# Reordering the work of the q, k, v stage of a two-layer transformer block: combination of expert outputs, norms and transposes ahead of the projections, four x and y buffers

**Profiler page.** How to read it: one execution, slowest core, us unless ns; L and a number is a source line. 1 busy time by engine, 2 the same in 40 slices (tenths; PEclk the granted TensorE clock), 3 DMA queues, 4 the chain that set the end, 5 groups by cost and what they waited for, 6 DMA issues and landing times. The chain is left out here.

```text
span 2424.9 us, 36631 instructions; the slowest of 8 cores (2361.4 to 2424.9 us)
## 1 busy us (share of the span) xinstructions
PE 1661.9 (69%) x11104; PEld 932.3 (38%) x11104; DVE 865.8 (36%) x1536; ACT 826.8 (34%) x1357; POOL 669.6 (28%) x627
## 2 busy tenths in 40 slices
PE   2666889898961678868533655798888617999900
PEld 2332555555531334434212544454444313555400
DVE  1102444444347122212112777323233271333258
ACT  2312444444310222212113333365546302333333
POOL 2021100111100434323136453021111105554277
PEclk9766998999965799988776887697778658999955
DMA  9888577777760699999978441799997105879788
GB/s 178 150 147 139 101 144 142 137 136 125 124 140 23 127 198 207 203 202 206 211 204 235 152 150 62 152 146 124 153 142 152 66 19 186 278 244 313 308 274 298
DMA packets 118017, 405.97 MB, mean 167 GB/s; under 512 B 34762, under 2 KB 36554, under 8 KB 107728
## 3 DMA queue, kind: packets, MB, share of 16 engines
q0 software_dynamic: 73200, 252.47, 56.1%
q1 hardware_dynamic: 44640, 151.16, 17.9%
HBM read 785.66 MB, written 145.29 MB: 384 GB/s over the span
## 5 line engine op out<-in xcount | busy, mean ns | idle before, releaser
L1129 PE MATMUL ps<-pc_wall,pcv_hTv 128*128 x1568 | 401.0, 403 | 91.8 <-DMA pc_wall<-wgu,pc_lidx 90.0
L1129 PEld LDWEIGHTS ps<-pc_wall,pcv_hTv 128*128 128x128 bf16 x1568 | 156.6, 102 | 278.1 <-issue 152.4
L1067 POOL DMA_INDIRECT pc_ring<-h2d,pc_gid x98 | 98.3, 1004 | 394.8 <-PE ps L1138 300.7
L1129 PE MATMUL ps<-pc_wall,pcv_AT 128*128 x784 | 189.4, 385 | 25.4 <-DVE pcv_AT L1244 20.7
L1847 ACT ACTIVATE pe_PT<-ps 128x512 bf16<-128x512 f32 x312 | 163.5, 604 | 117.9 <-PE ps L1741 117.1
L1205 ACT ACTIVATE pcv_hTv<-ps 128x1024 bf16<-128x1024 bf16 x98 | 100.3, 1023 | 285.4 <-PE ps L1138 284.2
L389 POOL DMA_DIRECT2D pb_wa<-ada_w x40 | 22.7, 567 | 518.3 <-PE ps L436 355.2
L1211 ACT ACTIVATE pcv_sg<-ps 128x512 bf16<-128x512 f32 x98 | 58.5, 597 | 308.5 <-PE ps L1129 245.7
L519 PE MATMUL ps<-pb_wout,pb_prodT 128*128 128x512 bf16 x576 | 143.3, 412 | 13.9 <-DVE pb_tmp L700 13.9
L485 PE MATMUL ps<-pb_hTg,pb_win 128*128 128x256 bf16 x1152 | 138.5, 284 | 18.4 <-DMA pb_win<-a_w_in 12.3
L488 PE MATMUL ps<-pb_win,pb_hTg 128*128 128x512 bf16 x576 | 138.7, 405 | 9.5 <-DMA pb_win<-a_w_in 9.5
(11 more groups left out here) (258 smaller groups left out, 2712.1 us busy)
## 6 DMA issues: line engine op xcount, KB each, us to landing
yd<-pcu_ysb SPq DMA_DIRECT2D x66, 512.0 KB
pb_wa<-ada_w POOLq DMA_DIRECT2D x40, 512.0 KB, 8.0
wgu_bf<-wgu POOLq DMA_DIRECT2D x9, 2048.0 KB, 100.7
yd<-pcv_ysb SPq DMA_DIRECT2D x32, 512.0 KB
wgu_bf<-wgu POOLq DMA_DIRECT2D x16, 896.0 KB, 14.8
xd<-pb_xr SPq DMA_DIRECT2D x18, 512.0 KB, 8.7
pd_xb<-xd SPq DMA_DIRECT2D x18, 512.0 KB
wdn_bf<-wdn POOLq DMA_DIRECT2D x9, 1024.0 KB, 113.0
```

Of the source, the lines that this page charges most:

```text
L1067: E.rows_in[v % RING].landed(e.indirect_dma_start(out=ring[:, v % RING, :], out_offset=None, in_=C.h2d, in_offset=bass.IndirectOffsetOnAxi ...
L1129: return e.add_instruction(mybir.InstMatmult(name=nc.get_next_instruction_name(), engine=mybir.EngineType.PE, ins=[rhs, e.lower_ap(lhsT, f ...
```

**Starting point.**

| | before |
|---|---|
| median of 3 runs | 2437.89 us (2431.53 to 2511.96) |
| profiled execution, time | 2426.44 us |
| profiled execution, span of the slowest core | 2424.9 us |
| spans of the 8 cores | 2361.4 to 2424.9 us |
| q, k, v projections: first and last q/k matmul | 1306.3 and 1528.2 us from the span's start |
| busy share of the span, TensorE / VectorE / ScalarE / GpSimd | 69% / 36% / 34% / 28% |

**Computes.**

```python
D_MODEL = 1024; SEQ = 2048; CTX_LEN = 256; HEAD_DIM = 64; B_KV_HEADS = 4; TOP_K = 2

def rmsnorm(x, g):
    xf = x.astype(jnp.float32)
    y = xf * lax.rsqrt(jnp.mean(xf * xf, axis=-1, keepdims=True) + EPS)
    return (y * g.astype(jnp.float32)).astype(x.dtype)

def modulate(h, shift, scale):
    return h * (1 + scale) + shift

def apply_rope(x, ang):
    ...
    out = jnp.stack([x1 * cos - x2 * sin, x2 * cos + x1 * sin], axis=-2)
    return out.reshape(b, n, hh, d)

# in moe: each token has two experts, with gates that sum to 1
        out = out + gates[..., e:e + 1] * y

# end of layer 0
            cx = cx + cg2 * out[:, :n_ctx]
            x = x + g2 * out[:, n_ctx:]

# start of layer 1
        h = modulate(rmsnorm(x, norm1_g[i]), sh1, sc1)
        hc = modulate(rmsnorm(cx, norm1_g[i]), csh1, csc1)

# window_gqa: q has 16 heads, k and v have 4
    q, k, v = qkv_split(h @ w_qkv)
    qc, kc, vc = qkv_split(hc @ w_qkv)
    q = apply_rope(q, ang)
    k = apply_rope(k, ang)
```

**Change tried.** The x and y rings have four buffers. `summed` runs two groups ahead, `stats` at the end of the group before; GpSimd issues the gathers of tile n+4 right after the addition of tile n; the transposes stand behind the fourth unit (behind the sixth in group 0), and of the two tiles of a group the second is evicted by ScalarE and the first by VectorE. The diff, where `% 3` that became `% YR` alone is left out:

```diff
@@ stage_qkv
+    YR = 4
-    yb = [R.t("yb%d" % i, [128, 2, D], F32) for i in range(3)]
-    xb = [R.t("xb%d" % i, [128, D], F32) for i in range(3)]
+    yb = [R.t("yb%d" % i, [128, 2, D], F32) for i in range(YR)]
+    xb = [R.t("xb%d" % i, [128, D], F32) for i in range(YR)]
...
-    hT_done = stage_ev(C, "d", "hT_done")
+    hT_dve = stage_ev(C, "d", "hT_dve")
+    hT_act = stage_ev(C, "d", "hT_act")
...
         @block.gpsimd
         def _(e):
             for n in range(2):
-                gathers(C, e, y_in, yb, n, 3, n)
+                gathers(C, e, y_in, yb, n, YR, n)
             w_in.landed(e.dma_start(out=wv[:], in_=I.wvv.rearrange("(c p) f -> p c f", p=128)), 0)
             w_in.landed(e.dma_start(out=perm[:], in_=I.perm), 1)
             w_in.landed(e.dma_start(out=wq[:].rearrange("p k c f -> p (k c f)"), in_=I.wqk), 2)
+            for n in range(2, YR):
+                gathers(C, e, y_in, yb, n, YR, n)
             v_ones.up(e.memset(C.v_sb[:], 1.0), 0)
             e.wait_ge(gbc_in.sem, gbc_in.at(0))
             for n in range(NT0):
-                if n + 2 < NT0:
-                    if n >= 1:
-                        e.wait_ge(x_add.sem, x_add.at(n - 1))
-                    gathers(C, e, y_in, yb, n + 2, 3, n + 2)
                 e.wait_ge(y_sum.sem, y_sum.at(n))
...
+                if n + YR < NT0:
+                    e.wait_ge(x_add.sem, x_add.at(n))
+                    gathers(C, e, y_in, yb, n + YR, YR, n + YR)
 
         @block.scalar
...
                 e.wait_ge(v_mm.sem, v_mm.at(g))
                 v_done.up(e.activation(out=C.v_sb[:, 2 * g:2 * g + 2, :, 0:64], in_=C.ps[7][:, :].rearrange("p (t h d) -> p t h d", t=2, d=64), func=AF.Copy), g)
 
-            e.wait_ge(zeroed.sem, zeroed.at(0))
-            for n in range(2):
-                first(n)
-            for n in range(2):
-                stats(n)
-                first(n + 2)
-                normed(n)
-            e.wait_ge(v_ones.sem, v_ones.at(0))
-            for g in range(NG):
-                todo = [w for w in work if w[0] == g]
-                for n in (2 * g + 2, 2 * g + 3):
-                    if n < NT0:
-                        stats(n)
-                        if n + 2 < NT0:
-                            first(n + 2)
-                values(g)
-                for w in todo[0:2]:
-                    unit(w)
-                for n in (2 * g + 2, 2 * g + 3):
-                    if n < NT0:
-                        normed(n)
-                for w in todo[2:]:
-                    unit(w)
-
-        @block.vector
-        def _(e):
-            e.memset(eps[:], EPS)
-            e.memset(ss[:], 0.0)
-            zeroed.up(e.drain(), 0)
-
-            def summed(n):
-                e.wait_ge(y_first.sem, y_first.at(n))
-                y_sum.up(e.scalar_tensor_tensor(out=yb[n % 3][:, 1, :], in0=yb[n % 3][:, 1, :], scalar=C.gate[:, 1, n:n + 1], in1=yb[n % 3][:, 0, :],
-                                                op0=ALU.mult, op1=ALU.add), n)
-
-            def inverse(n):
-                e.wait_ge(root.sem, root.at(n))
-                rstd_done.up(e.reciprocal(out=rstd[:, n:n + 1], in_=rstd[:, n:n + 1]), n)
-
             def evac(n):
                 e.wait_ge(tr_done.sem, tr_done.at(n))
                 if n >= 4:
                     e.wait_ge(qk_mm.sem, qk_mm.at((n // 2 - 2, 5)))
-                affine_evac(C, e, False, hT_done, n, hTg[n // 2 % 2], n % 2 * 128, ps_bf16(C, n % 2), 1, who(n))
+                affine_evac(C, e, True, hT_act, n, hTg[n // 2 % 2], 128, ps_bf16(C, 1), 1, who(n))
+
+            e.wait_ge(zeroed.sem, zeroed.at(0))
+            first(0)
+            first(1)
+            stats(0)
+            first(2)
+            stats(1)
+            first(3)
+            normed(0)
+            normed(1)
+            evac(1)
+            for n in (2, 3):
+                stats(n)
+                first(n + 2)
+            e.wait_ge(v_ones.sem, v_ones.at(0))
+            for g in range(NG):
+                todo = [w for w in work if w[0] == g]
+                values(g)
+                for w in todo[0:2]:
+                    unit(w)
+                if g + 1 < NG:
+                    normed(2 * g + 2)
+                    normed(2 * g + 3)
+                for w in todo[2:3]:
+                    unit(w)
+                if g + 3 < NG:
+                    first(2 * g + 6)
+                for w in todo[3:4]:
+                    unit(w)
+                if g + 3 < NG:
+                    first(2 * g + 7)
+                for w in todo[4:5]:
+                    unit(w)
+                if g + 1 < NG:
+                    evac(2 * g + 3)
+                if g + 2 < NG:
+                    stats(2 * g + 4)
+                for w in todo[5:6]:
+                    unit(w)
+                if g + 2 < NG:
+                    stats(2 * g + 5)
+
+        @block.vector
+        def _(e):
+            e.memset(eps[:], EPS)
+            e.memset(ss[:], 0.0)
+            zeroed.up(e.drain(), 0)
+
+            def summed(n):
+                e.wait_ge(y_first.sem, y_first.at(n))
+                y_sum.up(e.scalar_tensor_tensor(out=yb[n % YR][:, 1, :], in0=yb[n % YR][:, 1, :], scalar=C.gate[:, 1, n:n + 1], in1=yb[n % YR][:, 0, :],
+                                                op0=ALU.mult, op1=ALU.add), n)
+
+            def inverse(n):
+                e.wait_ge(root.sem, root.at(n))
+                rstd_done.up(e.reciprocal(out=rstd[:, n:n + 1], in_=rstd[:, n:n + 1]), n)
+
+            def evac(n):
+                e.wait_ge(tr_done.sem, tr_done.at(n))
+                if n >= 4:
+                    e.wait_ge(qk_mm.sem, qk_mm.at((n // 2 - 2, 5)))
+                affine_evac(C, e, False, hT_dve, n, hTg[n // 2 % 2], 0, ps_bf16(C, 0), 1, who(n))
 
             def rotated(w):
                 g, u = w
...
                 rot_done.up(e.tensor_tensor(out=dst(w), in0=t1[r % 2][:].rearrange("p (c n) -> p c n", c=2),
                                             in1=t2[r % 2][:].rearrange("p (c n) -> p c n", c=2), op=ALU.add), w)
 
-            for n in range(2):
-                summed(n)
-            for n in range(2):
-                inverse(n)
-                summed(n + 2)
+            summed(0)
+            summed(1)
+            inverse(0)
+            summed(2)
+            inverse(1)
+            summed(3)
+            evac(0)
             e.wait_ge(rope_in.sem, rope_in.at(1))
             for g in range(NG):
                 todo = [w for w in work if w[0] == g and g > 0]
-                evac(2 * g)
-                evac(2 * g + 1)
-                for n in (2 * g + 2, 2 * g + 3):
-                    if n < NT0:
-                        inverse(n)
-                for w in todo[0:3]:
+                if g + 1 < NG:
+                    inverse(2 * g + 2)
+                    inverse(2 * g + 3)
+                if g + 2 < NG:
+                    summed(2 * g + 4)
+                for w in todo[0:1]:
                     rotated(w)
-                for n in (2 * g + 4, 2 * g + 5):
-                    if n < NT0:
-                        summed(n)
-                for w in todo[3:]:
+                if g + 2 < NG:
+                    summed(2 * g + 5)
+                for w in todo[1:4]:
+                    rotated(w)
+                if g + 1 < NG:
+                    evac(2 * g + 2)
+                for w in todo[4:]:
                     rotated(w)
 
         @block.tensor
...
             def tr(n):
                 e.wait_ge(xn_done.sem, xn_done.at(n))
                 if n >= 2:
-                    e.wait_ge(hT_done.sem, hT_done.at(n - 2))
+                    ev = hT_act if n % 2 else hT_dve
+                    e.wait_ge(ev.sem, ev.at(n - 2))
                 for k in range(8):
                     m = e.transpose(out=ps_bf16(C, n % 2)[:, k * 128:(k + 1) * 128], in_=xn[n % 2][:, k * 128:(k + 1) * 128], identity=C.ident_b[:])
                 tr_done.up(m, n)
...
             e.wait_ge(w_in.sem, w_in.at(2))
             for g in range(NG):
                 h = hTg[g % 2]
-                e.wait_ge(hT_done.sem, hT_done.at(2 * g + 1))
+                e.wait_ge(hT_dve.sem, hT_dve.at(2 * g))
+                e.wait_ge(hT_act.sem, hT_act.at(2 * g + 1))
                 if g >= 1:
                     e.wait_ge(v_done.sem, v_done.at(g - 1))
                 for ii in range(2):
...
                     if last is not None:
                         turned(last)
                     last = w if g > 0 else None
-                if g + 1 < NG:
-                    tr(2 * g + 2)
-                    tr(2 * g + 3)
+                    if g + 1 < NG and w[1] == (5 if g == 0 else 3):
+                        tr(2 * g + 2)
+                        tr(2 * g + 3)
                 if last is not None:
                     turned(last)
```

(39 more changed lines are left out.)

**Forecast.** The prediction took a TensorE-VectorE eviction loop to bound the q, k, v stage, then VectorE: 27.2 - 21 = 6.2 us, over seven periods 43 us, so 2438 - 43 = 2395 us, range 2372 to 2422 us.

**After the run.** Change in run time: -1.6%.

The kernel after takes 2392.53 us (median of 5 runs) against 2437.89 us before (median of 5); the ratio is 0.9839, with a 95% interval of 0.9802 to 0.9876. Some executions have one die, or both, at a lower granted clock and are some per cent longer; they count in the medians (2512.64 us is one of the five after) and not in the ratios, so a kernel with one undisturbed run has no ratio. By the ratio the gain is 39 us (0.0161 of 2437.89), though the two medians lie 45 us apart. On the slowest core it lies inside the stage of q, k and v and nowhere else: from the first v matmul of the first group to that of the last, TensorE needed 210.1 us before and 171.4 us after (38.7 us less), while the part up to there (1303.2 and 1304.7 us) and the part from the stage's last v matmul to the end of the span (908.5 and 907.2 us) stayed as they were.

A forecast was written before the change was run, and what follows sets the result against it.

The forecast's parts named there:

- The wait for the evictions would almost vanish: Long groups of the q, k, v stage: TensorE's end-of-group wait, 10.07 us of a 27.23 us period, should almost vanish.
- VectorE would bound what is left: q, k, v period: VectorE busiest, 17.6 us after sharing evictions, 19.9 us with slowed additions, about 21 us with gaps.
- Three more slow additions in a group, +2.3 us: VectorE's last additions of units: beside GpSimd 1.46 us instead of 0.69; about three more of six run slow, +2.3 us.
- TensorE and ScalarE are no limit: q, k, v period: TensorE needs at most 16.35 us; ScalarE rises from 10.99 to about 13 us; neither limits.
- strongest way to a slower kernel: ScalarE's fixed order stalls TensorE's three banks each group and at the start: period 28 us or more, time 2450 us.
- Seven periods, each 6.2 us shorter, 43 us: q, k, v stage: period falls from 27.2 to 21 us over seven full periods; first group and start give or take 5 us.
- the likeliest case: Whole kernel's time: change within 2%, chance 0.59, against 0.37 for faster and 0.04 for slower by over 2%.

**Why the prediction was right.**

**The main cause.** The kernel became 39 us faster because the period of a group in the q, k, v stage fell from 27.4 to 21.9 us. Two loops of nearly the same length had held it: VectorE's evictions behind all six rotations, and y's way through VectorE's sum, GpSimd's multiplication and addition and ScalarE's squares, one group ahead of its use. With the transposes and evictions moved forward alone, the period was 26.7 us and the kernel 0.5% faster; with everything but that move, 24.1 us and 1.0% faster; with both, 21.9 us and 1.6% faster. Put in order, the move shortened the stage by 10.2 us, the earlier sums and squares with their fourth buffer by another 15.1 us, and ScalarE's share of the evictions by the last 13.4 us.

**The wait for the evictions would almost vanish.** Right: TensorE's idle time ahead of the v matmuls went from 75.1 to 14.5 us over the nine groups, and from 10.1 us to at most 1.5 us in a full group. But it was no measure of the gain, since TensorE's idle time partly moved: 22.0 us now stand ahead of the permutation matmuls, nearly all of a group's last unit, which wait for ScalarE's copy of it (4.8 us before).

**VectorE would bound what is left.** The engine was right: with the second eviction given back to VectorE the period grew from 21.9 to 24.0 us, by the 2.1 us of that eviction. The reason given was only half right, since VectorE bounds through a chain and is not full. The prediction put 19.9 us of work and 1.1 us of gaps into 21 us; measured were 19.0 us of work and 2.9 us of gaps in 21.9 us, most of them the 2.41 us in which VectorE waits for the first copy of the group. The two terms were mis-sized in opposite directions, 0.9 us too much work and 1.8 us too few gaps, so it is partly luck that 21 us came so near to 21.9 us.

**Three more slow additions in a group, +2.3 us.** The mechanism was right and the size too large, because the count started too low. The prediction took one addition of a group for slow, 1.46 us at 1424.34 us; the kernel before had a second one, already inside the 19.71 us of work from which the sum started:

```profile
1427.10 1.45 DVE L1485 TENSOR_TENSOR pd_kT<-pdh_t,pdh_t 128x512 bf16<-128x512 f32 x1
```

The kernel after has three, of q alone (1.25, 1.72 and 1.46 us in the group at 1391.42 us). Counting all additions of seven groups, their time went from 39.1 us to 45.8 us, 1.0 us for each group. Two of the 14 sums of y in these groups took 3.38 us in place of 1.28 us, which is another 0.6 us for each group on average. With GpSimd's two operations cut to 32 of 1024 columns all additions took 0.69 us, and the period fell from 21.9 to 20.2 us (19.2 to 20.2 us over the eight cores), with the permutation waiting for ScalarE's copy.

**TensorE and ScalarE are no limit.** Right that neither is one, with one size missed: TensorE has 16.9 us in a period, where at most 16.35 us and quicker v matmuls were forecast; most of its v matmuls still took about 3.5 us, see below. ScalarE has 12.9 us, against about 13 forecast. Yet ScalarE's fixed order, which the prediction named as its strongest way to a slower kernel (a period of 28 us), is nearly a limit: the copy of the sixth unit stands behind an eviction and the squares. It hides behind VectorE's chain by 0.7 to 1.5 us only.

**Seven periods, each 6.2 us shorter, 43 us.** The right count and a step somewhat too large: the five middle periods gave 27.4 us where the sum had 31.0, the last one 4.4 instead of 6.2, groups 0 and 1 together 6.9 where it had 6.2. That makes 38.7 us in the stage, and 39 us in the time by the ratio. The median, 2392.53 us, lies 2.5 us from the 2395 us forecast and well inside the range of 2372 to 2422 us, and the change stays within 2%, as the likeliest case had it. That nearness flatters the sum, which had 43 us: the two medians happen to lie 45 us apart where the ratio gives 39 us.

**What the prediction did not see.** It took the loop of the evictions for the only one before the change. The trace of before also shows ScalarE's squares waiting 5.70 us for GpSimd's second addition, which ends at 1436.27 us, 13.2 us after the second sum of y (at 1423.03 us):

```profile
1433.93 2.34 POOL L1391 TENSOR_TENSOR pd_xb<-pd_xb,pd_yb 128x1024 f32<-128x1024 f32 x1 [0.20 <-POOL pd_yb L1388]
...
1436.36 1.06 ACT L1401 ACTIVATE pdh_junk<-pd_xb 128x1024 bf16<-128x1024 f32 x1 [5.70 <-POOL pd_xb L1391]
```

Whoever had added up y's loop from that timeline (three rotations 6.2 us, a sum 1.3, GpSimd 14.4, squares 1.6, product and copies 2.5, together 26.0 us, an estimate) would have known that the transposes' move alone could give about one microsecond a group, and that the earlier sums were needed for more. Measured, it gave 0.7 us.

**What to carry to other kernels.**

- A long wait in front of one instruction sets only an upper bound on what its removal brings: here half of a wait of 10 us went away and the period fell by 0.7 us. Add up the other closed loops of the stage from the timeline (each engine's step, back to the same step of the next group) and take the longest that stays.
- When two loops have nearly the same length, test and make the two changes together: each alone looks like a small gain (10.2 and 21.0 us here, 38.7 us together). A ring of buffers belongs to the order that runs it ahead; with one buffer less, two thirds of this stage's gain were gone.
- Where a chain and not an engine's sum binds, moving work off the chain's engine pays one for one only until the next chain, here 0.7 to 1.5 us away on ScalarE.

**What the runs showed of the hardware.**

**VectorE's additions beside GpSimd.** An addition of 128x512 with both inputs in SBUF took 0.69 us alone and up to 2.84 us beside a GpSimd multiplication or addition of 128x1024. All 93 additions of over 0.8 us between 1300 and 1500 us, on the slowest cores of the six kernels that keep GpSimd's operations whole, ended 0.54 to 0.57 us after a GpSimd operation; with GpSimd on 32 columns none was longer than 0.74 us. The multiplications that read one input from PSUM stayed at 0.67 to 0.69 us beside the same operations. It goes the other way too: in the kernel before, GpSimd's multiplication that began at 1421.98 us, 1.05 us before a sum of y ended on VectorE, took 3.26 us in place of 2.35 us. The Trainium skill, "SBUF — State Buffer", section "Who interferes with whom", has the pair of ports that VectorE and GpSimd share as an exclusive lock, for which a VectorE instruction with two SBUF inputs contends with a GpSimd instruction that reads SBUF, while one with at most one SBUF input does not. The traces agree: a share of bandwidth would not end at a fixed distance behind GpSimd's end.

**The clock of the v matmuls.** In the kernel after, sixteen v matmuls took 1.91 us in the group at 1348.07 us and 3.57 us in the one at 1413.36 us. Windows over just these matmuls (columns as in the busy times of one window above, the granted clock third from last):

```profile
1348.07:1349.98 1.91, 1.91 (x18) 1.71 (x19) 1.81 (x4) 0.58 (x3) 0.01 (x1) 1.00 0.81 268
1413.36:1416.93 3.57, 3.57 (x17) 2.52 (x18) 3.36 (x7) 0.00 (x0) 0.00 (x0) 0.50 0.79 297
```

The granted clock was 1.00 in the one, which is 2.4 GHz, and 0.50 in the other, 1.2 GHz. The Trainium skill, "TensorE: Matmul & The Clock Gate", section "What's actually happening", has 1.2 GHz as the idle clock; the trace agrees with its 0.50. Ahead of the 3.57 us TensorE had idled 3.52 us in front of the permutation and 0.69 us behind it, ahead of the 1.91 us it had idled 3.13 us and next to nothing. The length of that idle time alone does not settle it: on core 3 of the kernel after with GpSimd on 32 columns it was 3.52 us in each group, and the v matmuls took 1.91 us in two groups and 3.0 to 3.6 us in four. There the price can be read: a full group whose v matmuls took 1.91 us lasted 18.2 us, one whose v matmuls took 3.0 us or more 19.9 us. So the v matmuls mostly kept their 3.57 us of before although their own wait had gone; that this is so because the idle time had only moved in front of the permutation is likely and was not tested.

**Eight evictions of 128x128.** In a row they took 2.90 us on ScalarE and 2.10 us on VectorE, though a single one has a median span of 472 and 331 ns (465 ns on ScalarE in the kernel before); the spans overlap, so eight took 2.90 us and not the 3.7 us that the prediction allowed as the most.
